# Down projections of four feed-forward blocks: 14 of 22 row tiles as seven pairs of seven products, sums on GpSimd

## The chip, the cores and the metric

The kernel runs on one core of a Trainium2 chip. The metric is the device time of one execution in microseconds; before the change it is 2670.33 us, the median of three runs (2670.25 to 2670.37).

## The reference

A sequence of 512 tokens of width 1024 (float32) passes through two macaron layers and two hybrid layers. Each macaron layer is feed-forward block, mixer (a gated recurrence and a windowed attention side by side), feed-forward block; so there are four feed-forward blocks, and the change is in these:

```
def swiglu(h, w_gate, w_up, w_down):
    return (jax.nn.silu(h @ w_gate) * (h @ w_up)) @ w_down

h = rms_norm(x, gn[0])
x = x + 0.5 * rms_norm(swiglu(h, w_ffn1_gate[l], w_ffn1_up[l], w_ffn1_down[l]), gn[1])
```

`w_gate` and `w_up` are 1024 x 2816, `w_down` is 2816 x 1024. 2816 is 22 row tiles of 128 (`KF`). The hybrid layers (projection, differential attention, retention, pooling, output projection) follow and are not touched.

## The kernel before

**Three passes.** Every float32 product is made of three float16 matmuls: high by high, high by low, low by high (`product`, L471 to L475, and L596 to L598 in the fast units). Each weight slot is therefore loaded to `stage` (two slots of 2048 float32 columns, filled by SP's queue), copied by ScalarE to `w_hi` in float16, and VectorE writes the rest, `stage` times a scale less `w_hi`, to `w_lo` (`lo`, L1105). SP refills a slot when VectorE signals `split` for it.

**A feed-forward block** has two stages. In the first, 22 units each make one row tile of the hidden layer, 128 rows by 512 tokens, for gate and up. The first four units are plain. The 18 that follow (`fast_unit`) compute the block product of two halves of the model width by two halves of the tokens with seven products in place of eight, 84 matmuls of 256 columns. They need sums of weights and of activations: `weight_sums` (VectorE, L1228 to L1233) makes four sums of 128x512 per unit from `stage` to `sums`, ScalarE (`high_sums`, L1982 and L1984) and VectorE (`low_sums`, L1245 and L1247) split them, `low_direct` (L1238) splits the plain parts. ScalarE also takes intermediate products out of PSUM (`grab`, L1989); TensorE waits for these copies (`copied`) before its third, fifth, sixth and seventh part of a unit. When a unit ends, VectorE adds the gate's second half (`gate_second`, L1253), ScalarE applies silu (L1994), VectorE multiplies by up (`gated`, L1268 and L1269), ScalarE writes the high and VectorE the low half of the hidden tile (L1999, L1275). The order on every engine is written out by hand: `step` on VectorE is gate_second, weight_sums, gated, low_direct, gate_first, low_sums, up_second, gated_low, and two steps make one turn of the loop.

**The down stage** multiplies the hidden layer (22 row tiles, tokens as the stationary operand) by `w_down`, one half of 512 columns after the other, six slots of 3 or 4 row tiles each (`DOWN`), one PSUM bank per block of 128 tokens: 264 matmuls of 512 columns a half. The first half is parked in `y0g` by VectorE, the second half ends in `tail`, where each token block is squared and summed by ScalarE, added to `x` by VectorE (`post`), normed (`pre`) and transposed by TensorE for the next stage.

**GpSimd** has little to do: three sums of activations a block (`h_forms`, L2393), the recurrence's differences (L2346) in the mixer, the pooling ladder (L2381), and the DMAs that spread the bias rows to `rel_copies`.

The cross-engine counts are kept by `Tally`; `PER1` lists how much each semaphore moves in a layer.

## Time and profile before

| what | value |
| --- | --- |
| runs | 2670.25 to 2670.37 us, median 2670.33 |
| span of the profiled execution | 2668.5 us; with what lies around it 1.8 us below the median of the runs, and its own time lies among them |
| TensorE busy | 2656.6 us, 100% of the span, 17772 matmuls |
| VectorE busy | 1822.5 us, 68% |
| ScalarE busy | 1337.7 us, 50% |
| GpSimd busy | 136.5 us, 5% |
| granted TensorE clock | 0.999 on average |
| DMA | 266.23 MB, 100 GB/s on average |

The busy shares are averages over stages of different kinds. The matmuls' own durations overlap (a matmul of 256 columns is shown with 0.27 us while the next starts 0.11 us later), so the price of one is read from start to start. The same holds by some hundredths for VectorE and ScalarE.

### The profile page before, as it was taken

The numbers are of one execution on the slowest core, as the hardware profiler recorded it, in microseconds if no ns is written. First come the engines' busy times: TensorE is split into PE (matmuls) and PEld (weight loads), VectorE is DVE, ScalarE is ACT, GpSimd is POOL, SyncE is SP. The second block draws the span as 40 slices with busy tenths as digits, with TensorE's granted clock in tenths as the row PEclk, the third lists the DMA queues.
The fourth block names the chain that finished last, engine by engine and source line by source line (L and its number), as shares of the span: only waits on it lengthen the run. The fifth ranks groups of instructions, "written<-read, shape, count | busy, mean of one in ns | idle before, by whom it ended". The sixth has DMA issues, their size and how long they took to land.

```text
span 2668.5 us, 45121 instructions
## 1 busy us (share of the span) xinstructions
PE 2656.6 (100%) x17772; PEld 1741.6 (65%) x17772; DVE 1822.5 (68%) x2792; ACT 1337.7 (50%) x2284; POOL 136.5 (5%) x119
## 2 busy tenths in 40 slices
PE   9999999999999999999999999999999999999999
PEld 6886476654688646886476654688646556465664
DVE  7995385666899528994385665899526786557854
ACT  5664265552566425663265542566424654336452
POOL 1000012100100001000022100100000002000020
PEclk9999999999999999999999999999999999999999
DMA  5443321223344333443322223444323232321312
GB/s 170 115 121 107 122 80 59 88 67 104 91 120 116 116 98 95 121 115 107 122 80 67 81 74 104 116 125 111 121 100 119 72 95 72 111 84 64 111 64 87
DMA packets 313358, 266.23 MB, mean 100 GB/s; under 512 B 8796, under 2 KB 276316, under 8 KB 312576
## 3 DMA queue, kind: packets, MB, share of 16 engines
q1 hardware_dynamic: 310192, 254.31, 30.8%
q10 hardware_dynamic: 2416, 7.84, 1.1%
q0 software_dynamic: 608, 2.11, 0.3%
q8 instruction: 98, 1.61, 0.3%
q14 instruction: 44, 0.36, 0.0%
HBM read 257.40 MB, written 4.21 MB: 98 GB/s over the span
## 4 chain that ended last, share of the span: by engine, by line
PE 97%; DVE 1%; DMA 0%; DVEq 0%; ACT 0%; SPq 0%; issue 0%; ACTq 0%
PE pu L473 15%; PE pu L475 15%; PE pu L474 15%; PE pm L473 6%; PE pm L475 6%; PE pm L474 6%; PE pu L596 6%; PE pu L598 6%; PE pu L597 6%; PE pm L596 2%; PE pm L598 2%; PE pm L597 2%; PE pm L912 2%; PE pm L668 2%; PE pm L898 1%; PE pm L926 1%
## 5 line engine op out<-in xcount | busy, mean ns | idle before, releaser
L1105 DVE SCALAR_TENSOR_TENSOR w_lo<-stage,w_hi 128x2048 f16<-128x2048 f32 (+1 forms) x152 | 342.9, 2256 | 367.0 <-ACT w_hi L1885 363.3
L1885 ACT ACTIVATE w_hi<-stage 128x2048 f16<-128x2048 f32 (+1 forms) x143 | 265.9, 1859 | 529.4 <-PE pm L475 377.9
L473 PE MATMUL pu<-h_hi,w_hi 128*128 128x512 f16 x912 | 346.3, 380 | 0.0
L475 PE MATMUL pu<-h_hi,w_lo 128*128 128x512 f16 x912 | 345.6, 379 | 0.0
L474 PE MATMUL pu<-h_lo,w_hi 128*128 128x512 f16 x912 | 345.6, 379 | 0.0
L473 PE MATMUL pu<-w_hi,arena 128*128 128x512 f16 x512 | 194.0, 379 | 0.0
L474 PE MATMUL pu<-w_lo,arena 128*128 128x512 f16 x512 | 194.0, 379 | 0.0
L475 PE MATMUL pu<-w_hi,arena 128*128 128x512 f16 x512 | 194.0, 379 | 0.0
L473 PE MATMUL pm<-w_hi,arena 128*128 128x512 f16 x512 | 194.0, 379 | 0.0
L474 PE MATMUL pm<-w_lo,arena 128*128 128x512 f16 x512 | 194.0, 379 | 0.0
L475 PE MATMUL pm<-w_hi,arena 128*128 128x512 f16 x512 | 194.0, 379 | 0.0
L1975 ACT ACTIVATE w_hi<-stage 128x768 f16<-128x768 f32 (+1 forms) x140 | 120.0, 857 | 112.7 <-PE pu L598 112.7
L473 PEld LDWEIGHTS pu<-h_hi,w_hi 128*128 128x128 f16 x912 | 90.2, 99 | 121.9 <-issue 31.8
L475 PEld LDWEIGHTS pu<-h_hi,w_lo 128*128 128x128 f16 x912 | 89.2, 98 | 107.7
L596 PE MATMUL pu<-arena 128*128 128x256 f16 x576 | 157.0, 273 | 0.5 <-ACT arena L1989 0.5
L596 PE MATMUL pu<-h_hi,w_hi 128*128 128x256 f16 x576 | 157.0, 273 | 0.2 <-DVE w_lo L1238 0.2
L598 PE MATMUL pu<-h_hi,w_lo 128*128 128x256 f16 x576 | 157.0, 273 | 0.0
L597 PE MATMUL pu<-arena 128*128 128x256 f16 x576 | 157.0, 273 | 0.0
L598 PE MATMUL pu<-arena 128*128 128x256 f16 x576 | 157.0, 273 | 0.0
L597 PE MATMUL pu<-h_lo,w_hi 128*128 128x256 f16 x576 | 157.0, 273 | 0.0
L474 PEld LDWEIGHTS pu<-h_lo,w_hi 128*128 128x128 f16 x912 | 89.2, 98 | 90.2
L1238 DVE SCALAR_TENSOR_TENSOR w_lo<-stage,w_hi 128x1536 f16<-128x1536 f32 x72 | 126.1, 1751 | 0.0
(345 smaller groups left out, 6222.4 us busy)
## 6 DMA issues: line engine op xcount, KB each, us to landing
stage<-in_w_in_dram SPq DMA_DIRECT2D x144, 512.0 KB, 4.5
stage<-in_w_ffn_gate_dram SPq DMA_DIRECT2D x88, 512.0 KB, 3.9
stage<-in_w_ffn_up_dram SPq DMA_DIRECT2D x88, 512.0 KB, 5.1
stage<-in_w_ffn_down_dram SPq DMA_DIRECT2D x80, 512.0 KB, 4.0
stage<-in_w_out_dram SPq DMA_DIRECT2D x40, 512.0 KB, 4.2
stage<-in_w_ffn_down_dram SPq DMA_DIRECT2D x16, 256.0 KB, 4.2
stage<-in_w_branch_hgrn_dram SPq DMA_DIRECT2D x8, 512.0 KB, 3.4
stage<-in_w_branch_attn_dram SPq DMA_DIRECT2D x8, 512.0 KB, 4.6
```

Of the source, the lines that this page charges most:

```text
L473: nc.tensor.matmul(ps, w1, r_hi, start=first, stop=False)
L474: nc.tensor.matmul(ps, w1, r_lo, start=False, stop=False)
L475: return nc.tensor.matmul(ps, w2, r_hi, start=False, stop=last)
L596: nc.tensor.matmul(ps, w1, r1, start=first and k == 0, stop=False, skip_group_check=not first)
L597: nc.tensor.matmul(ps, w1, r2, start=False, stop=False, skip_group_check=not first)
L598: last = nc.tensor.matmul(ps, w2, r1, start=False, stop=k == 3, skip_group_check=not first)
L668: last = nc.tensor.matmul(pm[i % 2][:, b * P // 2:(b + 1) * P // 2].rearrange("p (n l) -> p n l", l=half), lev[:, 2 * pair + 1, b * P:(b + ...
L912: last = nc.tensor.matmul(ps[:, b * P:(b + 1) * P], AT[:, kb, b * P:(b + 1) * P], v_tok[:, kb, hd * P:(hd + 1) * P], start=kb == 0, stop=k ...
L1105: V.scalar_tensor_tensor(out=w_lo[:, s, 0:n], in0=stage[:, s, 0:n], scalar=WSCALE, in1=w_hi[:, s, 0:n], op0=ALU.mult, op1=ALU.subtract).th ...
L1238: V.scalar_tensor_tensor(out=w_lo[:, s, 512:], in0=stage[:, s, 512:], scalar=WSCALE, in1=w_hi[:, s, 512:], op0=ALU.mult, op1=ALU.subtract) ...
L1885: A.activation(w_hi[:, s, 0:n], stage[:, s, 0:n], ACT.Copy, scale=WSCALE).then_inc(hi_split, 1)
L1975: return A.activation(w_hi[:, s, first:last], stage[:, s, first:last], ACT.Copy, scale=WSCALE)
```

## The change

The 22 row tiles of a down projection are divided anew. Tiles 4 to 17 become seven pairs; a pair of row tiles, two halves of the tokens (256 each) and two quarters of the columns (256 each) are a 2x2 block product that is done with seven products. The eight tiles 0 to 3 and 18 to 21 stay plain and come last in each half. A half now has four paired slots, of 2, 2, 1 and 2 pairs, and two plain slots of four tiles. The seven products go to seven PSUM banks; ScalarE and VectorE combine them (`grab_products`, `combine`) in `y0g` or `y1s` while the plain slots run, and the plain sums are added afterwards (`add_half`, and `add` in `turn_down`).

The pairs need sums of activations: GpSimd makes four of 128x256 per pair (`act_forms`), ScalarE and VectorE split them. All weight sums, those of the fast units and those of the paired slots, are made on GpSimd. The DMA of the bias rows moves from GpSimd's queue to ScalarE's, the four that spread them to SP's, after the first block. The arena grows, and some buffers in it move.

The diff, cut to its core:

```diff
-DOWN = (3, 3, 4, 4, 4, 4)
+DOWN_PAIRS = ((0, 1), (2, 3), (4,), (5, 6))
+DOWN_PLAIN = (0, 18)
+PAIRS = 7
+QUARTER = 256
+PRODUCTS = ((True, 2, 0), (True, 3, 1), (False, 0, 4), (False, 1, 5), (True, 0, 3), (False, 2, 2), (True, 1, 6))
...
 # SP
+            def pair_slot(s, src, pairs, first_col):
+                n, first = len(pairs), PLAIN + 2 * pairs[0]
+                for e, col in enumerate((first_col + QUARTER, first_col)):
+                    for r in range(2):
+                        half(s, (2 * e + r) * n * QUARTER, src[:, first:first + 2 * n, col:col + QUARTER].rearrange("p (i r) n -> p r i n", r=2)[:, r], n, QUARTER)
...
+                    if l == 0:
+                        sp.wait_ge(bounce, 16)
+                        for hd in range(A_HEADS):
+                            sp.dma_start(rel_copies[hd], bass.AP(rel_rows.tensor, hd * 2 * T, [[0, P], [1, 2 * T]])).then_inc(spread, 16)
...
 # TensorE
+            def paired_half(where, first_half):
+                for i, pairs in enumerate(DOWN_PAIRS):
+                    s, q = i % 2, len(pairs) * QUARTER
+                    pe.wait_ge(split, t.next("split"))
+                    pe.wait_ge(a_ready, t.now("a_ready") + PLAIN + 3 * (pairs[-1] + 1))
+                    if i == 0 and first_half:
+                        pe.wait_ge(evac, t.now("evac") + 1)
+                    for n, (own, at, quarter) in enumerate(PRODUCTS):
+                        if n == 2:
+                            pe.wait_ge(split_s, t.next("split_s"))
+                        if i == 0 and first_half and n == 5:
+                            pe.wait_ge(evac, t.now("evac") + 2)
+                        if i == 0 and not first_half and n >= 4:
+                            pe.wait_ge(y_add, t.now("y_add") + n - 2)
+                        w_1, w_2 = (w_hi[:, s], w_lo[:, s]) if own else first_w[s]
+                        for j in range(2):
+                            for m, pair in enumerate(pairs):
+                                cols = slice(at * q + m * QUARTER, at * q + (m + 1) * QUARTER)
+                                c = slice(quarter * QUARTER + j * P, quarter * QUARTER + (j + 1) * P)
+                                last = product(where[n][:, j * QUARTER:(j + 1) * QUARTER], as_hi[:, pair, c], as_lo[:, pair, c], w_1[:, cols], w_2[:, cols],
...
 # VectorE: a step of the fast units
                     gate_second(1 - s, sets[1 - s])
-                    weight_sums(1 - s)
                     gated(1 - s, sets[1 - s])
-                    low_direct(1 - s)
+                    low_direct(1 - s, HD, landed)
                     gate_first(s, sets[s])
                     low_sums(1 - s)
                     up_second(s)
-                    gated_low(1 - s, f)
+                with v.Fori(0, PAIRS) as j, t.steps(j, PAIRS, dict(...)):
+                    pair = bass.ds(j, 1)
+                    step(1)
+                    pair_low(0, pair)
+                    step(0)
+                    pair_low(1, pair)
+                    forms_low(pair)
...
-            def low_direct(s):
-
+            def low_direct(s, q=HD, landed=UNIT_LAND):
+                t.next(f"land{s}", landed)
+                v.wait_ge(s_ready, t.next("s_ready"))
                 v.wait_ge(hi_split, t.next("hi_split"))
...
+            def pair_low(s, pair):
+                v.wait_ge(ah_ready, t.next("ah_ready"))
+                c, w = (slice(QUARTER, 3 * QUARTER), T) if s else (slice(0, QUARTER), QUARTER)
+                V.tensor_tensor(as_lo[:, pair, c], tb[:, s, 0:w].unsqueeze(1), as_hi[:, pair, c], ALU.subtract).then_inc(a_ready, 1)
+            def forms_low(pair):
+                v.wait_ge(fh_ready, t.next("fh_ready"))
+                c = slice(3 * QUARTER, 7 * QUARTER)
+                V.tensor_tensor(as_lo[:, pair, c], sq_flat.unsqueeze(1), as_hi[:, pair, c], ALU.subtract).then_inc(a_ready, 1)
...
+            def combine(out_, banks, signals):
+                m1, m2, m6, m7, m5, m3, m4 = (b[:].rearrange("p (j c) -> p j c", j=2) for b in banks)
...
+                V.tensor_tensor(out_[:, tok0, col0], m2, g1, ALU.add).then_inc(signals[0], 1)
+                V.tensor_tensor(u2, m6, g1, ALU.add).then_inc(signals[1], 1)
+                V.tensor_tensor(u3, m7, u2, ALU.add).then_inc(signals[2], 1)
+                V.tensor_tensor(out_[:, tok1, col1], g5, u3, ALU.add).then_inc(signals[3], 1)
+                V.tensor_tensor(g5, u2, g5, ALU.add)
+                V.tensor_tensor(out_[:, tok1, col0], m3, g5, ALU.add).then_inc(signals[4], 1)
+                V.tensor_tensor(out_[:, tok0, col1], m4, u3, ALU.add).then_inc(signals[5], 1)
+            def add_half(banks):
+                for b in range(NB):
+                    V.tensor_tensor(y0g[:, b], banks[b][:], y0g[:, b], ALU.add).then_inc(y_add, 1)
...
+            def turn_down(banks, src, gain):
+                def add(b):
+                    v.wait_ge(y_done, t.next("y_done"))
+                    V.tensor_tensor(y1s[:, b], banks[b][:], y1s[:, b], ALU.add).then_inc(y_add, 1)
...
 # ScalarE
+                def forms_high(pair):
+                    s_.wait_ge(f_ready, t.next("f_ready"))
+                    A.activation(as_hi[:, pair, 3 * QUARTER:7 * QUARTER], sq_flat.unsqueeze(1), ACT.Copy).then_inc(fh_ready, 1)
...
+            A.dma_start(rel_rows, rel_row).then_inc(bounce, 16)
...
 # GpSimd
+            def weight_sums(s, q=HD, landed=UNIT_LAND):
+                first, second, third, fourth = (stage[:, s, q * i:q * (i + 1)] for i in range(4))
+                s1, s2, s3, s4 = (sums[:, 4 * s + i, 0:q] for i in range(4))
+                g.wait_ge(land[s], t.next(f"land{s}", landed))
+                g.wait_ge(split_s, t.next("split_s"))
+                G.tensor_tensor(s1, first, second, ALU.add)
+                G.tensor_tensor(s3, third, first, ALU.subtract)
+                g.drain()
+                G.tensor_tensor(s2, s1, third, ALU.subtract)
+                g.drain()
+                G.tensor_tensor(s4, fourth, s2, ALU.subtract).then_inc(s_ready, 1)
+            def act_forms():
+                f1, f2, f3, f4 = (sq_flat[:, QUARTER * i:QUARTER * (i + 1)] for i in range(4))
+                g.wait_ge(evac, t.next("evac", 2))
+                g.wait_ge(a_ready, t.next("a_ready", 3))
+                G.tensor_tensor(f1, tb[:, 0, HT:], tb[:, 0, 0:HT], ALU.subtract)
+                G.tensor_tensor(f3, tb[:, 1, HT:], tb[:, 0, HT:], ALU.subtract)
+                g.drain()
+                G.tensor_tensor(f2, tb[:, 1, HT:], f1, ALU.subtract)
+                g.drain()
+                G.tensor_tensor(f4, tb[:, 1, 0:HT], f2, ALU.subtract).then_inc(f_ready, 1)
...
+                with g.Fori(0, PAIRS) as j, t.steps(j, PAIRS, dict(land0=32, land1=32, split_s=2, evac=2, a_ready=3)):
+                    weight_sums(0)
+                    weight_sums(1)
+                    act_forms()
```

## Rows read from the trace of the kernel before

**Rows 1.** Windows, fast stage: us, then busy by engine (instructions), clock, DMA, GB/s.
```profile
core 0: us, PE busy (x) PEld busy (x) DVE busy (x) ACT busy (x) POOL busy (x), PEclk, DMA share, GB/s
52.50:214.00 161.50, 160.48 (x1435) 139.68 (x1433) 156.71 (x228) 102.03 (x169) 0.00 (x0) 1.00 0.40 109
```

**Rows 2.** Timeline of ScalarE, fast stage, then down stage: start, us, engine, line.
```profile
107.10 0.84 ACT L1975 ACTIVATE w_hi<-stage 128x768 f16<-128x768 f32 x1 [1.72 <-PE pu L598]
107.85 0.61 ACT L1994 ACTIVATE tc<-ta 128x512 f32<-128x512 f32 x1
108.41 0.38 ACT L1989 ACTIVATE arena<-pu 128x256 f32<-128x256 f32 x1
108.69 0.84 ACT L1975 ACTIVATE w_hi<-stage 128x768 f16<-128x768 f32 x1
...
116.27 0.84 ACT L1975 ACTIVATE w_hi<-stage 128x768 f16<-128x768 f32 x1 [1.72 <-PE pu L598]
...
309.25 1.91 ACT L1885 ACTIVATE w_hi<-stage 128x2048 f16<-128x2048 f32 x1 [8.45 <-PE pm L475]
...
319.61 1.91 ACT L1885 ACTIVATE w_hi<-stage 128x2048 f16<-128x2048 f32 x1 [8.45 <-PE pm L475]
```

**Rows 3.** Timeline of VectorE, one unit of the fast stage; last, two operations of 1024.
```profile
110.17 0.42 DVE L1268 SCALAR_TENSOR_TENSOR tb<-pu,tc 128x256 f32<-128x256 f32 x1
110.51 0.42 DVE L1269 SCALAR_TENSOR_TENSOR tb<-arena,tc 128x256 f32<-128x256 f32 x1
110.84 1.75 DVE L1238 SCALAR_TENSOR_TENSOR w_lo<-stage,w_hi 128x1536 f16<-128x1536 f32 x1
112.51 0.41 DVE L1258 TENSOR_TENSOR ta<-arena,pu 128x256 f32<-128x256 f32 x1
112.84 0.68 DVE L1245 SCALAR_TENSOR_TENSOR w_lo<-arena,w_hi 128x512 f16<-128x512 f32 x1
113.44 1.75 DVE L1247 SCALAR_TENSOR_TENSOR arena<-arena 128x1536 f16<-128x1536 f32 x1
115.11 0.42 DVE L1263 TENSOR_TENSOR arena<-arena 128x256 f32<-128x256 f32 x1
115.45 0.68 DVE L1275 TENSOR_TENSOR arena<-tb,arena 128x512 f32 x1
116.27 0.42 DVE L1253 TENSOR_TENSOR ta<-arena,pm 128x256 f32<-128x256 f32 x1
...
720.84 2.35 DVE L1204 TENSOR_TENSOR arena<-arena 128x1024 f16<-128x1024 f32 x2
```

**Rows 4.** Timeline of the first mixer, VectorE and GpSimd together.
```profile
392.87 2.28 DVE L1105 SCALAR_TENSOR_TENSOR w_lo<-stage,w_hi 128x2048 f16<-128x2048 f32 x1
393.36 2.69 POOL L2346 TENSOR_TENSOR arena<-arena 128x512 f32<-128x512 f32 x1 [4.63 <-PE pm L668]
395.07 1.26 DVE L1351 TENSOR_TENSOR arena<-arena 128x256 f32<-128x256 f32 x1
...
399.69 0.28 DVE L1355 TENSOR_TENSOR arena<-arena 128x128 f32<-128x128 f32 x1
...
400.27 2.15 POOL L2346 TENSOR_TENSOR arena<-arena 128x512 f32<-128x512 f32 x2 [3.89 <-PE pm L668]
400.36 1.14 DVE L1357 TENSOR_TENSOR arena<-arena 128x128 f32<-128x128 f32 x1
```

**Rows 5.** Timeline of GpSimd where VectorE stands: 512 columns, and 8 columns twice.
```profile
2212.06 1.04 POOL L2381 TENSOR_TENSOR arena<-arena 128x512 f32<-128x512 f32 x1 [181.59 <-DVEq L1719]
2213.25 0.36 POOL L2388 TENSOR_TENSOR arena<-arena,cst 128x8 f32<-128x8 f32 x2
```

**Rows 6.** Timeline of the first tail: VectorE's last norm, TensorE's transposes behind it.
```profile
347.59 0.75 DVE L1147 TENSOR_SCALAR arena<-x,st 128x1024 f32<-128x1024 f32 x1
...
349.67 1.04 PE L498 MATMUL pm<-ident,arena 128*128 128x128 f32 x8
```

**Rows 7.** DMA issues: KB each, median us to landing.
```profile
rel_copies<-rel_rows POOLq DMA_DIRECT2D x4, 512.0 KB, 4.8
```

**Rows 8.** Windows of TensorE alone, at the start: us, busy, clock, DMA, GB/s.
```profile
8.00:12.00 4.00, 2.48 (x14) 0.73 1.19 307
```

More of the change, by code:

```diff
@@ new lines, in ffn @@
+                slot_ks = [[(at, 4 * i + at) for at in range(4)] for i in range(2)]
+                b0, b1, b2, b3 = banks
+                o0, o1, o2, o3 = old
+                paired_half((b3, b0, b1, o3, b2, o1, o2), True)
+                plain_banks = o0, b3, b0, b1
+                for i in range(2):
+                    unit_ready(banks=False)
+                    if i == 0:
+                        pe.wait_ge(comb, t.now("comb") + 2)
+                    pe.wait_ge(a_ready, t.now("a_ready") + (KF + PAIRS if i else PLAIN))
+                    for at, k in slot_ks[i]:
@@ L1309, in step @@
                     up_second(s)
[L1310 to L1324 removed]
+                with v.Fori(0, PAIRS) as j, t.steps(j, PAIRS, dict(unit_done=2, land0=32, land1=32, act_done=2, hi_split=2, copied=8, s_ready=2,
+                                                                   s_split=2, ah_ready=2, fh_ready=1)):
+                    pair = bass.ds(j, 1)
[4 more added lines that the diff above has]
+                    forms_low(pair)
@@ L1325, in ffn @@
+                step(1)
+                plain_low(0, 4)
+                step(0)
+                plain_low(1, 5)
+                step(1, PAIR_LAND)
+                plain_low(0, 6)
+                gate_second(1, sets[1])
+                gated(1, sets[1])
+                low_direct(1, HD, PAIR_LAND)
+                low_sums(1)
+                plain_low(1, 7)
                 if layer is not None:
                     layer_gains(layer)
+                b0, b1, b2, b3 = banks
+                o0, o1, o2, o3 = old
@@ L2033, in ffn @@
                 high_sums(0, 0, 4)
-                step(0, None, plain=True)
+                step(0, plain=True)
                 t.next("evac", PLAIN - 2)
-                with s_.Fori(0, FAST // 2 - 1) as j, t.steps(j, FAST // 2 - 1, dict(unit_done=2, land0=32, land1=32, pre_act=2, prod=8, s_ready=2, evac=2)):
-                    step(1, bass.ds(j * 2 + PLAIN, 1))
-                    step(0, bass.ds(j * 2 + PLAIN + 1, 1))
-                for s in range(2):
-                    hi(s, DOWN[s] * HD)
-                    silu(s)
-                    if s == 0:
-                        grab(1, sets[1][0], 0)
-                        grab(1, sets[1][0], 1)
-                        grab(1, sets[1][2], 3)
-                        grab(1, sets[1][0], 2)
-                    gated_high(s, slice(KF - 2 + s, KF - 1 + s))
+                with s_.Fori(0, PAIRS) as j, t.steps(j, PAIRS, dict(unit_done=2, land0=32, land1=32, pre_act=2, prod=8, s_ready=2, evac=2, f_ready=1)):
+                    pair = bass.ds(j, 1)
+                    step(1)
+                    pair_high(0, pair)
+                    step(0)
+                    pair_high(1, pair)
+                    forms_high(pair)
+                step(1)
+                plain_high(0, 4)
+                step(0)
+                plain_high(1, 5)
+                step(1, landed=PAIR_LAND)
+                plain_high(0, 6)
+                s_.wait_ge(land[1], t.next("land1", PAIR_LAND))
+                s_.wait_ge(unit_done, t.next("unit_done"))
+                direct(1, HD, SLOT).then_inc(hi_split, 1)
+                silu(1)
+                high_sums(1, 0, 4)
+                plain_high(1, 7)
                 if set_up:
@@ new lines, in ffn @@
+            def ffn(before):
+                t.next("land0", 64)
+                t.next("land1", 64)
+                h_forms(before)
+                g.wait_ge(unit_done, t.now("unit_done") + 1)
+                weight_sums(0)
+                g.wait_ge(forms_ready, t.next("forms_ready"))
+                weight_sums(1)
+                t.next("evac", PLAIN)
+                t.next("a_ready", PLAIN - 3)
+                with g.Fori(0, PAIRS) as j, t.steps(j, PAIRS, dict(land0=32, land1=32, split_s=2, evac=2, a_ready=3)):
+                    weight_sums(0)
+                    weight_sums(1)
+                    act_forms()
+                weight_sums(0)
+                weight_sums(1)
+                t.next("evac", KF - PLAIN - 2 * PAIRS)
+                t.next("a_ready", KF + PAIRS - PLAIN - 3 * PAIRS + 3)
+                for _ in range(2):
+                    for i, pairs in enumerate(DOWN_PAIRS):
+                        weight_sums(i % 2, len(pairs) * QUARTER, PAIR_LAND)
+                    for s in range(2):
+                        t.next(f"land{s}", 32)
```

311 lines of the change are left out of this document (203 added, 108 removed).

## The prediction

> **What bounds the kernel now.** The windows come first. In the fast stage of the first block TensorE is busy 160.48 of 161.50 us at granted clock 1.00, and VectorE 156.71 of the same 161.50 [rows 1]. Two engines are at their limit there, TensorE by 1%, VectorE by 3%, and GpSimd does nothing. So every matmul saved is worth its full pitch, and any work or wait added to VectorE is worth as much once some 3% are used up.
>
> The timeline of ScalarE gives the price of a matmul [rows 2]. `direct` (L1975) starts when a fast unit ends, at 107.10 and again at 116.27: 9.17 us for 84 matmuls of 256 columns, 0.1092 us each. In the down stage L1885 starts when a slot ends, at 309.25 and 319.61: 10.36 us for 48 matmuls of 512 columns, 0.2158 us each. Two narrow matmuls cost 0.2184, 1.2% more than a wide one.
>
> **The gain: fewer matmuls.** Per half of the columns a down projection has 22 x 4 x 3 = 264 wide matmuls, 56.97 us. Afterwards seven pairs take 7 products x 2 token blocks x 3 passes = 42 narrow ones each, 294 x 0.1092 = 32.10 us, and eight plain tiles take 96 x 0.2158 = 20.72 us; together 52.82. That is 4.15 us less, in 2 halves of 4 blocks: **-33.2 us**.
>
> **The cost: GpSimd beside VectorE.** `weight_sums` (four 128x512 f32 operations a unit) goes from VectorE to GpSimd, and four 128x256 ones per pair (`act_forms`) are new there. On GpSimd a 128x512 f32 operation takes 1.04 us, a tiny one 0.18 [rows 5]; in a straight line between them 256 columns are 0.60 (an estimate). Per pair of units that is 8 x 1.04 + 4 x 0.60 = 10.7 us, well inside 18.34. By itself GpSimd would be no bound.
>
> But the two engines shut each other out [rows 4]. GpSimd's operation issued at 393.36 has 1.04 us of work and takes 2.69: it stands until VectorE's L1105 (two inputs in SBUF, from 392.87) is through at about 395.1. Then VectorE's next, L1351, at 395.07, takes 1.26 where a 256-column operation takes 0.42 [rows 3]: shut out for 0.84 to 0.86. At 400.36 L1357 takes 1.14, its twin L1355 just before 0.28: again 0.86. And GpSimd's second operation from 400.27 came after it, so the two alternate. I take 0.88 us as what one 512-column GpSimd operation holds, and 0.47 for one of 256 (0.60 less the same lead). For VectorE I take the start-to-start times [rows 3]: 0.34 for 256 columns, 0.60 for 512, 1.67 for 1536, and 1.13 for 1024.
>
> The Trainium skill states the same, in "SBUF — State Buffer", sections "SBUF: two separate sides" and "Who interferes with whom": a VectorE instruction with both inputs in SBUF and a GpSimd instruction that reads SBUF exclude each other for the whole instruction, while one with a single SBUF input goes free. The first half is what rows 4 show. The second half (that operations reading PSUM pass) decides only which of the small steps below are free, 0.34 us at a time; were they blocked too, the sum would be up to some 2 us a pair more.
>
> Which of VectorE's steps have both inputs in SBUF: the second half of `gated`, `low_direct`, `low_sums` (two), `up_second`, 0.34 + 1.67 + 0.60 + 1.67 + 0.34 = 4.62 a unit, 9.24 a pair; `pair_low` of 256 and 512 and `forms_low` of 1024 columns, 2.07 a pair. With GpSimd's 8 x 0.88 + 4 x 0.47 = 8.92 they make **20.2 us a pair** that can't overlap at all, where TensorE needs 18.34. This is the lower bound with the lock.
>
> The real period is a walk through VectorE's queue, in order.
> - Even unit. VectorE's own: six steps of 256 (`gate_second`, `gated` twice, `gate_first`, `up_second`, `pair_low`) 2.04, `low_direct` 1.67, `low_sums` 2.27: 5.98. It waits 0.66 for silu (0.56 from rows 2 and two semaphores), and for five GpSimd operations: the last sum of this slot's weights, 0.57 (the rest of it lies under silu), and four of the next slot's, 0.88, 0.54 (0.34 beside `gate_first`, which reads PSUM), 0.88, 0.88. Sum 10.39.
> - Odd unit. Own: five of 256 1.70, 3.94, `pair_low` 0.60, `forms_low` 1.13: 7.37. Waits: silu 0.66, ScalarE's second `direct` 0.37 (silu, `grab`, `direct` in rows 2 end later than `gated` now does), the four forms 0.17, 0.13, 0.47, 0.47, and, since `forms_low` needs ScalarE's `forms_high` and that needs the last form, two sums of the next weights in between, 0.88 twice. Sum 11.40.
> - The twelfth GpSimd operation lies beside `gate_second`. The pair: **21.8 us, 3.45 more than TensorE's 18.34**.
>
> How this reaches TensorE: its next unit waits at its third part for ScalarE's `grab`, which is queued behind `silu`, which waits for VectorE's `gate_second`. TensorE comes there 24 x 0.1092 = 2.62 us after the unit's end; `grab` is through 1.3 us after `gate_second` starts. So the slack is 1.3 us, once; after it five parts of 1.31 follow, and each unit ends 7.9 us after `gate_second`. Queued behind `low_direct` is `split`, on which the SP queue refills the stage; it has several microseconds left.
>
> Per block: the loop of seven pairs 7 x 3.45 = 24.2. The last four units have no forms: own 6.24 (with `plain_low` 0.60), silu 0.66, four sums 3.18: 10.1 for 9.17, of which two count before the last unit, 1.9. Less the slack 1.3: 24.8 us a block, **+99 us** for four. Bounds: 7 x (20.2 - 18.34) - 1.3 = 11.7 a block, +47, if both engines pack without a gap; 23 us a pair, +140, if the PSUM readers are shut out in part and the drains tell. I take the walk.
>
> **Edits that I cost at nothing.**
> - Down stage: a slot of two pairs gives VectorE 3.94 and GpSimd 3.5, 7.5 together, under 9.17 of TensorE; one of one pair half of each under 4.59. The sums out of PSUM (`combine`, `add_half`, some 0.6 each) lie under a slot. If slot (5, 6), with only 4.59 ahead of it, came late, it would cost 1 to 2 us, twice a block, up to 16 in all.
> - Tail: four additions (0.6 each) stand ahead of the squares. Now `pre` is issued at 347.59 and ends 348.34, and TensorE's transposes begin at 349.67 with no idle ahead [rows 6]: 1.3 us of cover for 0.6 to 1.2. Uncovered: under 1 us a block.
> - The bias rows' DMAs go from GpSimd's queue to those of ScalarE and SP: four of 512 KB, 4.8 us each by themselves [rows 7], ahead of the mixer's first weights, once. The stage is a unit ahead (10 us); if it isn't, some 5 us, once. Four DMAs for a slot in place of two, same bytes: SP has idle time. The arena's new addresses move no instruction. That VectorE no longer forms the weight sums is already in the walk, since its own steps there are counted without them.
>
> **Sum.** Own span 2668.5 - 33.2 + 99 = 2734; the runs' median of 2670.33 stands 1.8 above that span, so **2736 us**.
>
> **The rivals.**
> - *The lock packs well* (20.2 a pair): -33.2 + 47 = +14, 2684 us. For it: VectorE's waits for silu and ScalarE could hold GpSimd operations. Against: the sums of a slot have two drains and form one chain, and `act_forms` waits for `evac`. Chance 0.2, with what lies up to 2700.
> - *The other side: the sums hide.* VectorE's own 13.35 us a pair leave 5 us idle and 2.0 reading PSUM at a period of 18.34; if GpSimd's operations held VectorE for no more than that, only the -33.2 would be left: 2637, with the small things 2640. The point from which it decides is the pair's period: at 19.7 us the stall (7 x 1.36 - 1.3 = 8.3 a block) eats the gain. It needs GpSimd to hold under 0.75 us per sum with perfect packing, and rows 4 show 0.84 to 0.86 three times. Chance 0.11 for faster, 0.04 for a draw.
> - *The clock.* TensorE would now stand about 2 us in every 10. Once in this trace, in the window from 8 to 12 us, it was busy 2.48 of 4.00 and the granted clock was 0.73 [rows 8]; in the fast stage it would be busy 84%, much nearer to the 99% at clock 1.00 [rows 1]. If the clock fell for a tenth of 4 x 190 us of fast stage, another 50 us or so: 2785. Since VectorE would be the bound even then, it costs less than it seems. Chance 0.08.
> - *That the change doesn't do what it says*: the count of products is fixed by the loop; no chance of its own.
>
> **How the numbers follow.** The walk and its surroundings (2700 to 2775) have 0.57, tight packing 0.2, the clock or something heavier 0.08, faster 0.11, no change 0.04. A measurement of this kernel tells 0.2% (5 us) from nothing. The range 2675 to 2780 leaves out the 0.15 below and about 0.05 above.
>
> **What would show it.** In the fast stage's windows: TensorE's pitch unchanged at 0.109, but 9.17 us units at about 10.9, VectorE near 100%, GpSimd near 60% by issued time; `low_sums`' 512-column operation at 0.68 in some units and 1.5 in others; TensorE waiting for `grab`'s `copied`. GpSimd's sums should take 1.04 only where VectorE is idle, else up to 2.7. The down stage should shrink by 8.3 us a block. I am wrong if the fast units stay at 9.17 with GpSimd and VectorE both busy, or if waits show up in the down stage rather than in the fast one.

## The result and the profile after

The changed kernel takes 2828.7 us (2827.6 to 2830.4, the median of three runs), the kernel before 2670.3. One more execution took 3906 us, and one of a kernel of experiment 3 took 9014; both are left out as slow runs. The expectations below start from 2829.6, the median of all four. The ratio is 1.059, with an interval of 1.058 to 1.061: slower, as forecast, but by 158 us where 66 were forecast, and outside the range.

The page of the changed kernel: span and busy times.

```profile
span 2826.7 us, 48100 instructions
PE 2688.4 (95%) x18780; PEld 1861.3 (66%) x18780; DVE 2127.6 (75%) x2684; ACT 1411.0 (50%) x2396; POOL 1019.6 (36%) x642
```

Windows of the changed kernel, with the columns of [rows 1]: the first block's fast stage, its down stage, then two stretches of 10 us inside the fast stage.

```profile
63.00:272.00 209.00, 180.32 (x1506) 152.52 (x1507) 193.05 (x169) 111.22 (x184) 169.92 (x99) 0.93 0.34 96
272.00:375.00 103.00, 103.00 (x774) 75.48 (x772) 72.83 (x80) 43.62 (x55) 37.14 (x26) 1.00 0.42 139
120.00:130.00 10.00, 6.96 (x49) 5.31 (x47) 9.30 (x9) 5.02 (x9) 9.57 (x6) 0.83 0.03 7
130.00:140.00 10.00, 9.28 (x86) 8.08 (x84) 9.04 (x10) 5.65 (x11) 7.16 (x5) 1.00 0.37 100
```

The fast stage, 161.50 us long in [rows 1] with TensorE at 99%, now has TensorE at 86%, VectorE at 92% and GpSimd, idle before, at 81%. The down stage, shown for the first block, has TensorE busy without a gap. From the first to the last matmul of its fast units a block took 166.1 us (the first) or 164.7 us before, and takes 209.1, 209.3, 211.6 and 213.7 now: +183.4 us. From there to the tail's transposes it took 111.7 us and takes 104.2 and three times 103.4: -32.5 us. What is left of the difference of the spans, 158.2 us, is +7.3, of which 3.6 stand ahead of the first fast unit.

The waits of TensorE in the changed kernel: who released it, us in total, times, longest.

```profile
PE pu L633 <- ACT arena L2172: 118.5, 62, 3.2
PE pu L633 <- DVE w_lo L1301: 5.2, 4, 3.8
```

L2172 is ScalarE's `grab`, the first of which stands behind silu in its queue. The second row is a wait for a slot's first split; the 3.8 us stand ahead of the first fast unit of all. The kernel before waits for `grab` 0.8 us in all.

VectorE's timeline, one even unit of the changed kernel, `gate_second` to `gate_second`.

```profile
122.56 0.41 DVE L1316 TENSOR_TENSOR ta<-arena,pm 128x256 f32<-128x256 f32 x1
123.66 0.42 DVE L1331 SCALAR_TENSOR_TENSOR tb<-pu,tc 128x256 f32<-128x256 f32 x1 [0.69 <-ACT tc L2177]
124.00 1.46 DVE L1332 SCALAR_TENSOR_TENSOR tb<-arena,tc 128x256 f32<-128x256 f32 x1
125.38 2.82 DVE L1301 SCALAR_TENSOR_TENSOR w_lo<-stage,w_hi 128x1536 f16<-128x1536 f32 x1
128.12 0.41 DVE L1321 TENSOR_TENSOR ta<-arena,pu 128x256 f32<-128x256 f32 x1
128.45 1.42 DVE L1308 SCALAR_TENSOR_TENSOR w_lo<-arena,w_hi 128x512 f16<-128x512 f32 x1
129.80 2.82 DVE L1310 SCALAR_TENSOR_TENSOR arena<-arena 128x1536 f16<-128x1536 f32 x1
132.54 1.49 DVE L1326 TENSOR_TENSOR arena<-arena 128x256 f32<-128x256 f32 x1
133.96 0.41 DVE L1344 TENSOR_TENSOR arena<-tb,arena 128x256 f32 x1
134.29 0.41 DVE L1316 TENSOR_TENSOR ta<-arena,pm 128x256 f32<-128x256 f32 x1
```

GpSimd's timeline in the same unit: the weight sums.

```profile
125.14 1.44 POOL L2637 TENSOR_TENSOR arena<-stage 128x512 f32<-128x512 f32 x1
126.55 2.78 POOL L2638 TENSOR_TENSOR arena<-stage 128x512 f32<-128x512 f32 x1
129.47 1.53 POOL L2640 TENSOR_TENSOR arena<-arena,stage 128x512 f32<-128x512 f32 x1
131.14 2.61 POOL L2642 TENSOR_TENSOR arena<-stage,arena 128x512 f32<-128x512 f32 x1
```

Against [rows 3], the operations with both inputs in SBUF are each longer by one amount: L1332 1.46 for 0.42, L1301 2.82 for 1.75, L1310 2.82 for 1.75, L1326 1.49 for 0.42: 1.04 to 1.07 us. Those that read PSUM (L1316, L1331, L1321) keep 0.41 or 0.42, though GpSimd is at work. The two engines take turns: GpSimd's L2638 needs 2.78 because it stands behind L1301 and then runs. VectorE waits for another engine only 0.69 us in this unit and 0.69 and 0.25 in the next (for silu and for ScalarE's `direct`), and in this pair never for a signal of GpSimd. The unit takes 134.29 - 122.56 = 11.73 us, the odd one after it 12.38: 24.11 us a pair.

### The profile page after: what moved, and what is told of

It reads as the page before. It is cut to its first block, busy times and chain, and to the rows that moved or that the text cites. A ratio compares the mean times of both kernels' runs of the same rounds, so it can differ in the third digit from the quotient of the medians.

```text
span 2826.7 us, 48100 instructions
## 1 busy us (share of the span) xinstructions
PE 2688.4 (95%) x18780; PEld 1861.3 (66%) x18780; DVE 2127.6 (75%) x2684; ACT 1411.0 (50%) x2396; POOL 1019.6 (36%) x642
## 4 chain that ended last, share of the span: by engine, by line
PE 74%; DVE 14%; issue 6%; ACT 3%; DVEq 2%; DMA 1%; ACTq 0%; SPq 0%
PE pu L510 13%; PE pu L512 13%; PE pu L511 13%; PE pm L510 4%; PE pm L512 4%; PE pm L511 4%; PE pu L633 3%; DVE arena L1326 3%; PE pu L635 3%; PE pu L634 3%; PE pm L981 2%; DVE arena L1350 2%; PE pm L737 2%; DVE arena L1344 1%; PE pm L633 1%
## 5 line engine op out<-in xcount | busy, mean ns | idle before, releaser
L1175 DVE SCALAR_TENSOR_TENSOR w_lo<-stage,w_hi 128x2048 f16<-128x2048 f32 x120 | 280.4, 2337 | 113.1 <-ACT w_hi L2056 109.1
L2056 ACT ACTIVATE w_hi<-stage 128x2048 f16<-128x2048 f32 x111 | 211.6, 1906 | 267.2 <-PE pu L512 148.0
L1301 DVE SCALAR_TENSOR_TENSOR w_lo<-stage,w_hi 128x1536 f16<-128x1536 f32 (+1 forms) x104 | 241.7, 2324 | 87.2 <-ACT w_hi L2158 87.1
L633 PE MATMUL pu<-arena 128*128 128x256 f16 x576 | 172.0, 299 | 121.4 <-ACT arena L2172 118.5
L1310 DVE SCALAR_TENSOR_TENSOR arena<-arena 128x1536 f16<-128x1536 f32 (+1 forms) x104 | 243.8, 2344 | 0.0
L2637 POOL TENSOR_TENSOR arena<-stage 128x512 f32<-128x512 f32 (+1 forms) x104 | 149.0, 1433 | 226.4 <-DMA stage<-in_w_ffn_down_dram 145.2
L2638 POOL TENSOR_TENSOR arena<-stage 128x512 f32<-128x512 f32 (+1 forms) x104 | 205.4, 1975 | 0.0
L2642 POOL TENSOR_TENSOR arena<-stage,arena 128x512 f32<-128x512 f32 (+1 forms) x104 | 186.2, 1790 | 14.8
L2640 POOL TENSOR_TENSOR arena<-arena,stage 128x512 f32<-128x512 f32 (+1 forms) x104 | 184.5, 1774 | 14.8
L511 PE MATMUL pm<-w_lo,arena 128*128 128x256 f16 (+1 forms) x536 | 173.4, 324 | 0.0
L510 PE MATMUL pm<-w_hi,arena 128*128 128x256 f16 (+1 forms) x536 | 173.4, 323 | 0.0
L512 PE MATMUL pm<-w_hi,arena 128*128 128x256 f16 (+1 forms) x536 | 173.4, 323 | 0.0
L512 PE MATMUL pu<-w_hi,arena 128*128 128x512 f16 (+1 forms) x488 | 167.1, 342 | 0.0
```

The costliest lines, as they stand in the source:

```text
L510: nc.tensor.matmul(ps, w1, r_hi, start=first, stop=False, skip_group_check=shared)
L511: nc.tensor.matmul(ps, w1, r_lo, start=False, stop=False, skip_group_check=shared)
L512: return nc.tensor.matmul(ps, w2, r_hi, start=False, stop=last, skip_group_check=shared)
L633: nc.tensor.matmul(ps, w1, r1, start=first and k == 0, stop=False, skip_group_check=not first)
L1175: V.scalar_tensor_tensor(out=w_lo[:, s, 0:n], in0=stage[:, s, 0:n], scalar=WSCALE, in1=w_hi[:, s, 0:n], op0=ALU.mult, op1=ALU.subtract).th ...
L1301: V.scalar_tensor_tensor(out=w_lo[:, s, q:4 * q], in0=stage[:, s, q:4 * q], scalar=WSCALE, in1=w_hi[:, s, q:4 * q], op0=ALU.mult, op1=ALU. ...
```

## The experiments

All start from the changed kernel, but for the small kernel and the last three.

**1. Are the waits those of reading, or of order and queues?** All of GpSimd's sums and forms become fills (each twice), at the same places in its queue; one sum of 8 columns stands ahead of each four. Four filled sums take 5.4 us, about what four plain ones take by themselves (experiment 5: 1.22 us each).

```diff
-                G.tensor_tensor(s1, first, second, ALU.add)
+                G.tensor_tensor(small[:, 48:56], ones[:, 0:8], ones[:, 8:16], ALU.add)
+                filled(s1)          # two memsets with a drain; the same for s2 to s4 and f1 to f4
```

> The changed kernel, but every GpSimd step of the weight sums and the forms only writes (each two-input operation is replaced by two fills of the same destination with a drain between them, and one 8-column addition ahead), so the sums are zeros; GpSimd's time per step, its waits and its place in every queue stay. Theory (GpSimd's reads and VectorE's two-input operations shut each other out): the fast stage falls from 209 to about 165 us a block, no waits of TensorE for ScalarE's copies, clock 0.999, and what is left is the gain of the down stage: 2640 us, between 2634 and 2655. Rival (the queues' order: the forms wait for evac, forms_high and forms_low wait for the forms, and the next weight sums stand behind them): GpSimd's step times are kept, so it stays near 2829 us.

Measured: 2638.2 us, ratio 0.988 (0.986 to 0.990). The fast stages take 164.7 us, the down stages 103.4 (104.5 the first). The window:

```profile
120.00:130.00 10.00, 10.00 (x94) 8.96 (x92) 8.44 (x12) 7.13 (x12) 8.48 (x17) 1.00 0.39 107
```

GpSimd is busy 85% there, the new queues, DMAs and waits are all in place, and TensorE never stands in the fast stage. So the gain is real, the edits that the prediction costed at nothing cost about 1 us together, and the whole loss hangs on GpSimd's operations that read SBUF.

**2. The sums back on VectorE.** First the weight sums of the fast units alone (forms stay on GpSimd), then the forms as well.

```diff
+                    if landed == UNIT_LAND:
+                        unit_sums(1 - s)        # VectorE, as weight_sums before
-                    weight_sums(0)              # GpSimd
-                    weight_sums(1)
```

> The changed kernel with the weight sums of the 18 fast units a block back on VectorE, in their old place; the forms and the down stage's weight sums stay on GpSimd. Theory: VectorE per pair 18.06 as before, less 0.26 for pair_low, plus forms_low 1.13, plus four forms that shut it out for 0.74 each less 0.34 of overlap: 21.5 us; 7 x 3.2 less 1.3 of slack, 21 us a block, with the down stage's -33: about 2720 us (2700 to 2740). Rival (GpSimd's weight sums are harmless and the forms with their chain through three engines are the cost): it stays above 2800.

> As before, and the forms on VectorE too; GpSimd makes only the down stage's weight sums. Theory: no exclusion in the fast stage, VectorE alone over its period: 18.93 plus four 256-column steps 1.36 plus drains 0.45 is 20.7 us a pair; 7 x 2.4 less 1.3 is 15.6 a block, +62 less 33: about 2700 us (2685 to 2715), and less than with the forms on GpSimd. Rival: VectorE's own load is what counts, and taking GpSimd's share onto it makes it slower than the version with the forms on GpSimd.

Measured: 2763.6 us, ratio 1.035 (1.033 to 1.037), and 2719.9, ratio 1.019 (1.017 to 1.020). Both miss their ranges, the first by 24 us, the second by 5. In the first, a pair of units takes 12.78 + 8.68 us, the 21.5 that was forecast, or 12.78 + 9.83, up to 13.39 + 9.83 in the third block, and the last two units take 12.9 and 11.3 in place of 9.17; why some pairs are longer was not traced. The second has 11.93 + 8.68 = 20.6 a pair, forecast 20.7, and misses by the last two units (12.9 and 10.7 to 11.5), which the expectation had not counted. Between the two kernels only the forms move, and on GpSimd they cost 44 us more than on VectorE. Even with no GpSimd in the fast units, VectorE is 2.3 us a pair over TensorE's 18.34 by the forms and their splits. So VectorE has no room for the forms; but leaving them there and the weight sums where they were would have cost 109 us less than the change does.

**3. Sums or forms.** One kind is filled, the other read.

```diff
-                G.tensor_tensor(s1, first, second, ALU.add)               # first kernel: s1 to s4
+                filled(s1)
-                G.tensor_tensor(f1, tb[:, 0, HT:], tb[:, 0, 0:HT], ALU.subtract)   # second kernel: f1 to f4
+                filled(f1)
```

> The changed kernel with only the weight sums' GpSimd steps writing (fills, sums are zeros); the forms read as in the changed kernel. Theory (each reading GpSimd step costs VectorE its own length, and only where VectorE has no spare time does TensorE feel it): VectorE's own 13.35 us a pair, silu waits 1.4, 0.25 for ScalarE and four forms of 0.74 less 0.34 beside a PSUM reader, 17.6 us in all, is under TensorE's 18.34, so the fast stage stays near 165 to 167 us a block and the time at 2640 to 2650 us. Rival (the forms' chain through GpSimd, ScalarE and VectorE is what holds the queues up, whatever the weight sums do): over 2700 us.

> The other half: the forms' GpSimd steps only write (fills), the weight sums read. Theory: the exclusions of the forms fall away, 0.51, 0.11, 0.53 and 0.52 us in the odd unit, those of the eight weight sums stay: 22.4 us a pair in place of 24.1, 28 pairs, 48 us less: about 2782 us (2765 to 2800). Rival (the forms are the cost): near 2640 us.

Measured: 2662.1 us, ratio 0.997 (0.996 to 0.998), with the weight sums filled (10.87 + 8.3 = 19.2 us a pair, where 17.6 was forecast and TensorE's 18.34 would have been the limit); 2820.8, ratio 1.056 (1.054 to 1.058), with the forms filled. Both miss their ranges, by 12 and by 21 us. The weight sums carry the loss: alone they cost 183 us over the kernel of experiment 1, the forms alone 24, both together 191. So the costs do not add up, and beside the weight sums the forms are worth 8 us, not the 48 that the sum of their holds gave. In the second kernel the first units alternate 12.28 and 10.47 (22.75 a pair, 1.36 less than in the changed kernel); later ones alternate 14.37 and 9.7, again 24.1. In a pair of the later units VectorE stands 3.4 us in all for ScalarE and TensorE (1.6 in the changed kernel), so it does not set the period there alone. The clock is at half for 118.8 us in all; whether that is what costs the time there is open.

**4. The clock.** In the changed kernel the granted clock is at half for 123.8 us. 31 stretches, 112.6 us in all, lie in the fast stages, each at a wait of TensorE of 2.3 to 3.8 us (29 stretches of 3.4 us, two of 6.8); the other two lie at the kernel's start and end, where the kernel before has them too. Twelve matmuls more in each fast unit, into a bank that nobody reads, fill the wait.

```diff
+                for _ in range(12):
+                    nc.tensor.matmul(idle[:, 0:HT], h_hi[:, 0, 0:P], h_hi[:, 1, 0:HT], start=True, stop=True)
```

> The changed kernel with 12 extra matmuls of 256 columns (1.3 us, into an unused bank) in every fast unit, just ahead of TensorE's first wait for a copy, so that it stands less. Theory (VectorE sets the period of 24.1 us a pair, and TensorE's slow stretches lie inside its waits): the granted clock goes to about 1.0 and the time stays at 2829 us within 6. Rival (the fallen clock is part of the loss): 10 to 45 us faster.

Measured: 2862.2 us (2847 to 2873), ratio 1.071 (1.067 to 1.076): slower, which neither theory had. Two windows of it, the first block and the third.

```profile
100.00:110.00 10.00, 6.26 (x43) 4.76 (x41) 9.30 (x8) 4.29 (x7) 7.52 (x5) 0.83 0.00 0
1260.00:1270.00 10.00, 8.81 (x81) 7.90 (x82) 9.30 (x8) 5.71 (x10) 9.57 (x6) 1.00 0.32 90
```

In the third block the clock stays at 1.00, and from the fourth unit on the units take 12.38 and 11.73 us, just as in the changed kernel; in the fourth it falls once, for 3.4 us, and they take 12.46 and 11.73 from the eighth on. With the full clock nothing is gained, so the short drops of the changed kernel cost it nothing: VectorE sets the period. In the first two blocks the clock still falls, and units of 16.7 us alternate with 10.7: there TensorE has more to do, part of it at the half clock. What brings the clock down there and not in the later blocks is open.

**5. The price of one operation.** A small kernel has VectorE and GpSimd run bursts of operations on tiles of their own, alone and together.

```
V.tensor_tensor(vw[i][:, 0:256], va[:, 0:256], vb[:, 0:256], ALU.add)        # 16 times; also from PSUM; also copies
G.tensor_tensor(pw[i][:], pa[:], pb[:], ALU.add)                             # 8 times; also 256 columns;
                # also with pb's column 31 of every 64, repeated, as second operand; also fills
```

> A small kernel by itself (it copies x to the output, and computes nothing else of the reference): VectorE and GpSimd run rows of like operations alone and then together. Theory: VectorE additions of 256 columns with both inputs in SBUF come every 0.34 us alone and about 1.4 us apart beside GpSimd additions of 512 (0.34 plus a full 1.04 to 1.07), about 1.1 apart beside 256-column ones (0.73), about 1.2 (0.34 plus 0.86) if a second operand that is spread from one column per group, as in the mixer's L2346, is what made the 0.86 in the rows of before; they stay at 0.34 beside fills, and so do those that read one input from PSUM. Rival (the 0.86 holds for all kinds and the changed kernel's 1.07 has another cause): 1.2 apart in every reading case.

One execution. Its timeline, a row for each burst with the busy time of the whole: alone, then in pairs that start together.

```profile
5.84 5.45 DVE L61 TENSOR_TENSOR vw<-va,vb 128x256 f32<-128x256 f32 x16
21.63 9.79 POOL L99 TENSOR_TENSOR pw<-pa,pb 128x512 f32<-128x512 f32 x8 [19.92 <-DVEq L52]
37.26 8.16 POOL L107 TENSOR_TENSOR pw<-pa,pb 128x512 f32<-128x512 f32 x8 [0.18 <-DVEq L52]
...
53.17 13.98 DVE L61 TENSOR_TENSOR vw<-va,vb 128x256 f32<-128x256 f32 x16 [31.64 <-POOLq L95]
53.26 11.25 POOL L99 TENSOR_TENSOR pw<-pa,pb 128x512 f32<-128x512 f32 x8 [0.18 <-issue]
...
86.32 6.94 POOL L103 TENSOR_TENSOR pw<-pa,pb 128x256 f32<-128x256 f32 x8 [0.18 <-issue]
96.00 9.43 POOL L107 TENSOR_TENSOR pw<-pa,pb 128x512 f32<-128x512 f32 x8 [2.74 <-DVEq L52]
...
116.08 5.39 DVE L69 TENSOR_TENSOR vw<-ps,vb 128x256 f32<-128x256 f32 x16 [2.12 <-POOLq L95]
116.18 9.82 POOL L99 TENSOR_TENSOR pw<-pa,pb 128x512 f32<-128x512 f32 x8 [0.18 <-issue]
126.08 13.98 DVE L73 COPY vw<-va 128x512 f32<-128x512 f32 x16 [4.61 <-POOLq L95]
126.18 11.25 POOL L99 TENSOR_TENSOR pw<-pa,pb 128x512 f32<-128x512 f32 x8 [0.18 <-issue]
```

Alone a plain sum of 512 columns takes GpSimd 9.79 / 8 = 1.22 us, the one with the repeated operand 1.02. Beside VectorE's two-input operations (0.34 each) the two alternate: GpSimd's are 11.25 / 8 = 1.40 apart, so a plain sum holds 1.40 - 0.34 = 1.07 us (from the unrounded 1.406); one of 256 columns is 0.87 apart and holds 0.53; the one with the repeated operand stands 1.18 to 1.20 apart and holds 0.86. An input from PSUM, or a GpSimd fill, leaves both engines at their own pace (VectorE 0.33 to 0.34 us an operation). VectorE's copies are another matter: each has a single input, in SBUF, and yet they alternate with GpSimd's sums just as the two-input operations do, 1.40 us apart beside them and 0.34 once GpSimd is done. The fast units have no such copy on VectorE. GpSimd's operation of [rows 4], L2346, is of the kind with the repeated operand: it subtracts one column of each block from the whole block.

**6. The same inside the kernel.** In the fast units the second operand of each weight sum becomes one column of every 64, repeated; these sums and what follows from them have other values.

```diff
-                G.tensor_tensor(s1, first, second, ALU.add)
+                G.tensor_tensor(blocks(s1), blocks(first), short(second), ALU.add)   # short: [:, :, 31:32] to 8x64
```

> The kernel after, with one thing changed: in the fast units each of GpSimd's four weight sums (128x512) takes as its second operand one column of every 64, repeated, in place of a plain block of 512 columns (so these sums, and what follows from them, have other values; the number of operations, their order, their waits and their size stay). The small kernel measured that such an operation takes 1.02 us and holds VectorE's operations with two SBUF inputs for 0.86 us, a plain one 1.22 and 1.07. Theory (the forecast was missed because the hold of one sum was taken as 0.88 where it is 1.07): VectorE waits for some eight sums a pair of units, 8 x 0.21 = 1.7 us; a pair of units falls from 24.1 to about 22.4 us, so 7 x 1.7 + 0.8 for the last units = 12.7 us a block, 51 in all: 2779 us (2760 to 2800). Rival (the size of the hold does not matter, the pair's period is set by which operations meet and by ScalarE's chain, or by the clock): within 10 us of 2829.6.

Measured: 2768.6 us, ratio 1.037 (1.035 to 1.038), 60 us under the changed kernel. Its VectorE:

```profile
118.71 1.03 DVE L1332 SCALAR_TENSOR_TENSOR tb<-arena,tc 128x256 f32<-128x256 f32 x1
119.67 2.61 DVE L1301 SCALAR_TENSOR_TENSOR w_lo<-stage,w_hi 128x1536 f16<-128x1536 f32 x1
...
123.66 2.61 DVE L1310 SCALAR_TENSOR_TENSOR arena<-arena 128x1536 f16<-128x1536 f32 x1
```

L1301 waits 2.61 - 1.75 = 0.86 us in place of 1.07, and the pairs of units take 22.4 to 22.8 us, 22.6 on average, forecast 22.4. The fast stages come out 12.6 to 15.5 us shorter, the rest of the 60 us lies between them. The same operations in the same order, held 0.2 us less each, give back two thirds of the excess: the size of the hold was the larger part of the error. At nearly the hold that the prediction took, the kernel is still 32 us over its 2736; that third has other causes.

**7. A version that keeps the gain.** The kernel before, with its fast units untouched; the first half of the columns stays plain (22 tiles, six slots), and while it runs GpSimd adds high and low of the hidden tiles and makes the pairs' forms. Only the second half is paired, for half of the gain.

```diff
+                G.tensor_tensor(tb[:], a_hi[:, rows_], a_lo[:, rows_], ALU.add)      # GpSimd, then the four forms
...
+                for i, pairs in enumerate(DOWN_PAIRS):                               # second half only
+                    slot_free()
+                    pair_slot(i % 2, wd[which][l], pairs, HD)
```

> A version meant to beat both. The fast stage is that of the kernel before, to the instruction (weight sums on VectorE, no forms). The first half of a down projection is plain as before; while it runs, GpSimd makes the forms of the seven pairs from the hidden layer's high and low parts, ScalarE and VectorE split them. Only the second half is paired, with its weight sums on GpSimd. Theory: the fast stage stays at 164.7 us, the down stage loses one half's gain, 4.15 us a block, and GpSimd meets a VectorE with time to spare: 2670.3 - 16.6 = 2653.7 us (2651 to 2658). Rival (GpSimd's reads delay VectorE's splits enough to stall TensorE in the down stage too): 2665 or more.

Measured: 2700.8 us, ratio 1.012 (1.010 to 1.013), 47 us off, and over the 2665 from which its rival held. ScalarE's timeline at the first paired slot, and the operation of VectorE that TensorE waits for:

```profile
967.97 1.47 ACT L2165 ACTIVATE w_hi<-stage 128x1536 f16<-128x1536 f32 x1
973.28 0.63 ACT L2193 ACTIVATE w_hi<-arena 128x512 f16<-128x512 f32 x1 [3.84 <-POOL arena L2671]
973.81 1.47 ACT L2194 ACTIVATE arena<-arena 128x1536 f16<-128x1536 f32 x1
975.19 0.58 ACT L2213 ACTIVATE sq<-pm 128x512 f32<-128x512 f32 x1
...
973.28 2.80 DVE L1358 SCALAR_TENSOR_TENSOR w_lo<-stage,w_hi 128x1536 f16<-128x1536 f32 x1 [3.96 <-POOL arena L2671]
```

GpSimd finishes the seventh pair's forms at 967 and only then makes this slot's weight sums (L2671). ScalarE waits for them in order, and the squares that free the first half's banks (L2213) stand behind. VectorE's split of the slot (L1358) waits for the same sums; it ends at 976.08, and TensorE, which has stood 7.29 us, starts at 976.18. The clock is at half for 6.8 us around the end of the wait. In the second version VectorE makes the paired slots' weight sums, and the squares write to `y0g`:

```diff
+                    if 6 <= n < 6 + PAIRED:
+                        pair_weight_sums(s, len(DOWN_PAIRS[n - 6]) * QUARTER)        # VectorE
                     if i == 5:
                         park_early(banks)
```

> The version with only the second half of the columns paired, mended where it lost: VectorE (which has 6 us to spare in a slot of the down stage) makes the weight sums of the four paired slots, GpSimd only the 28 forms of the pairs; ScalarE and VectorE take each pair's form when it is there (pairs 2 and 3 behind the fourth slot, 4 and 5 behind the fifth, 6 behind the sixth) in place of waiting for it two slots early; the squares of the first half write to y0g and wait for no form. The computation is the reference's. Theory (the 47 us by which the first version missed its 2653.7 stood in queues: ScalarE and VectorE waiting in order behind GpSimd's late sums, 8.9 us of idle TensorE a block, and the clock behind it): no idle left, 103.37 + 4.15 = 107.5 us of down stage in place of 111.7, -16.6 in all: 2654 us (2650 to 2662). Rival (GpSimd's forms hold VectorE back in the down stage whatever the order): TensorE waits of 2 us or more a block remain, at the first and the third paired slot, and it is over 2665 us.

Measured: 2682.5 us, ratio 1.005 (1.003 to 1.006), 28 us off and over 2665 again, as its rival had it. One large kind of wait is left:

```profile
PE pm L510 <- DVE arena L1391: 17.2, 4, 4.6
```

L1391 is the park. VectorE's queue ahead of it held the split of the sixth pair's form, which waits for GpSimd, and four sums of 1.05 to 1.22 us beside GpSimd where 0.69 is their time alone. The third version puts these sums one slot earlier and the splits behind the park.

> The second version again with VectorE's order changed at one place: the weight sums of the second paired slot are made behind those of the first (ahead of the park), and the splits of the fourth to seventh pair's forms behind the park, so that nothing that waits for GpSimd stands ahead of the park. The computation is the reference's. Theory (the 4.2 us that TensorE stood in each block at the fourth product of the first paired slot came from VectorE's in-order queue: it waited for the sixth pair's form until 962.8, then made four sums, 1.21 to 1.05 us each beside GpSimd, and parked the first bank at 969.5, where TensorE wanted it at 966; the other 2.7 us a block are the clock behind the stand): 107.5 us of down stage, 2654 us (2650 to 2662), 0.6% under the kernel before. Rival (GpSimd's forms slow VectorE enough that another step is late, the split of the second paired slot's sums at 974, or the forms of the third slot at 981): a wait of 1 to 3 us a block stays, with the clock behind it 2660 to 2675 us.

Measured: 2660.1 us (2659.6 to 2661.7), ratio 0.9963 (0.9949 to 0.9976). That lies in the theory's range and at the lower end of the rival's; what is left of TensorE's waits at the paired slots is less than the rival's 1 us a block:

```profile
PE pu L510 <- DVE w_lo L1369: 1.8, 4, 0.5
```

It is 10 us faster than the kernel before. The fast stages take 164.7 us as before, the down stages 108.3 (110.4 the first) in place of 111.7: 11.6 us gained of the 16.6 in the matmuls. 0.45 us a block goes to the wait shown; the rest was not traced, nor were the 1.5 us that are lost outside these stages.

## Why the prediction was wrong

**Right: the gain.** -33.2 us was forecast, -32.5 measured in the down stages, 8.3 us a block and 7.5 in the first. With the reads gone (experiment 1) the kernel is at 2638, where the prediction's second rival had put it (2637 to 2640).

**Right: the mechanism and where it shows.** TensorE waits for `grab` in the fast stage, 118.5 us of it; no wait in the down stage; VectorE's own operations that read PSUM go free: experiment 5 has 16 of them in 5.39 us beside GpSimd's sums, where 16 from SBUF take 5.45 alone and 13.98 beside eight of these sums. The prediction gave the rule as "one with a single SBUF input goes free". That is too wide: the copies of experiment 5 have a single SBUF input and are held. The section "Who interferes with whom" of "SBUF — State Buffer" in the Trainium skill sets the free case outside VectorE's 2-port modes, in which an operation uses both of the engine's ports for its one input, and names copies among the operations that can enter them; the two rows of experiment 5 (13.98 us for 16 copies, 5.39 for 16 sums from PSUM) agree with it, though no run shows the mode itself. In the prediction's sum this changes nothing, since the steps that it lets pass read PSUM.

**Wrong: the hold of one GpSimd operation.** The step that failed is "I take 0.88 us as what one 512-column GpSimd operation holds, and 0.47 for one of 256". It is 1.07 and 0.53. The prediction took 1.04 us for the operation from [rows 5] and 0.84 to 0.86 for the hold from [rows 4], which show it at two operations, not at three as its rivals say. The operation of rows 4 reads its second operand repeated; experiment 5 gives just these numbers, 1.02 and 0.86, for that kind, and 1.22 and 1.07 for the plain sums of `weight_sums`. The shape in the row (128x512) was the same; the operand was not. Why L2381 of [rows 5] took 1.04 was not tried.

In the walk of the even unit, term by term: own work 6.05 (forecast 5.98); silu 0.69 (0.66); the three full sums 1.07 each (0.88), +0.57; the one beside `gate_first` 0.74 (0.54), +0.20; and the last sum of the slot 1.04 (0.57), +0.47, since the one before it now runs until 123.8 and leaves none of it to lie under silu. Sum 11.73 for 10.39. The odd unit: 12.38 for 11.40, from the four forms +0.4 and the two sums +0.4, the rest in small steps. Most of the forms' share is not the hold but an overlap that did not come: the first form holds `low_direct` for 0.51 us where 0.17 was taken. The pair is 24.11 for 21.8, and 28 pairs make 65 us of the 93 by which the time was missed.

**Wrong: the last units.** Forecast +1.9 us a block, measured +5.5. The last three intervals are 11.99, 9.67 and 11.37 us. The prediction had two of four units count. GpSimd's timeline has the second down slot's sums start only when its DMA has landed:

```profile
267.36 2.47 POOL L2637 TENSOR_TENSOR arena<-stage 128x512 f32<-128x512 f32 x1 [5.68 <-DMA stage<-in_w_ffn_down_dram]
```

They fall beside the last unit's splits. With the longer holds in the two intervals before it, that makes 14 us more over four blocks; no run takes these units alone. Another 5 us, not explained, are in the third and fourth blocks (last intervals up to 13.07; in the fourth, one unit in two takes 12.45 to 12.57), and 7 us lie outside the stages, 3.6 of them at the wait for the first fast slot's split.

**Clock.** The rival had the clock fall and cost 50 us. It fell (0.979 on average, 0.83 and 1.00 in turn in the windows) and cost nothing that the runs can show in this kernel: with it back at 1.00 the units keep their 12.38 and 11.73. Where TensorE has more to do, in the first two blocks of experiment 4, the units are longer and the clock falls for longer; which of the two comes first was not separated.

**The range.** By the prediction's own sum 23 us a pair cost 4 x (7 x 4.66 + 1.9 - 1.3) = +133 us, not the +140 of its text, and the upper end of the range, 2780, is 23.4 us a pair. All of it was built on the same hold. The range took its width from the order of the queues and none from the price of the operation, which the trace of before did not show for this kind of operand.

## What to carry to other kernels

Work moved to GpSimd isn't off the path when VectorE is near its limit: price it by what it takes from VectorE's operations with two inputs in SBUF (and its copies within SBUF), one hold each, and expect every one of them to meet a VectorE operation. The sum is a guide, not exact: experiment 3 has the forms worth 24 us or 8, by what else is there. Take the hold from an operation with the same operands, not just the same shape, and if the trace has none, put the doubt about it in the range. Where VectorE has time to spare the same work is cheap: in the down stages of the changed kernel GpSimd's weight sums cost TensorE no wait, and in the last version of experiment 7 its forms cost a wait of 0.45 us a block, once no queue that feeds TensorE stood in order behind GpSimd (5 us of that version's gain are missing in all).

## What the runs showed of the hardware

- GpSimd's sum of 512 f32 columns takes 1.22 us with two plain operands and 1.02 with one of them repeated; it holds VectorE for 1.07 or 0.86. With 256 columns it takes 0.68 and holds 0.53.
- A GpSimd fill doesn't hold VectorE's two-input operations at all (experiment 1 with GpSimd busy 85%), and VectorE's operations with one input in PSUM and one in SBUF neither wait nor slow GpSimd (9.82 us for 8 sums, 9.79 alone).
- A VectorE copy of 512 f32 columns within SBUF, one input alone, is held like the two-input operations: 0.34 us apart alone, 1.40 beside GpSimd's sums (experiment 5).
- At TensorE's waits of 2.3 to 3.8 us the granted clock fell to half (1.2 GHz) for 3.4 us, twice for 6.8, and came back, 31 times in the fast stages of the changed kernel.
